# Un-normalised keys read channel-major in a gated delta rule, with the norm in the decay table and the query transposes one gate unit later

## The chip, the cores and the metric

The kernel runs on one core of one Trainium2 chip. The metric is the device time of one execution in microseconds (us): the median of 3 runs was 921.76 us (921.55 to 922.35). "Lower" is better. The profile shows one execution, with its own time beside its span.

## The reference, cut to what matters

The program computes two transformer blocks on 256 tokens of width 1024. The change lies in the second one, in the gated delta rule (8 heads, key and value width 128; `w_in_2` gives queries, keys and values through a short convolution and a SiLU). In the reference:

```python
gq = l2_normalize(gq) * (GDN_HEAD_K ** -0.5)
gk = l2_normalize(gk)
beta = jax.nn.sigmoid(g_b)
...
g_cum = jnp.cumsum(g, axis=-1)
decay = jnp.where(incl, jnp.exp(g_cum[..., :, None] - g_cum[..., None, :]), 0.0)
k_beta = k * beta[..., None]
a_mat = jnp.where(strict, einsum('bhnid,bhnjd->bhnij', k_beta, k) * decay, 0.0)
sol = triangular_solve(a_mat + I, concat([v * beta, k_beta * exp(g_cum)]))
qk = jnp.where(incl, einsum('bhnid,bhnjd->bhnij', q, k) * decay, 0.0)
```

`a_mat` is called A here and `qk` is called P. Both have the plain key k on one side, multiplied by the 1/norm of its token, and k_beta or q on the other. The kernel takes chunks of 128 tokens, so there are NT = 2 chunks of 8 heads.

## The kernel before, in words

Almost all the work is weight streaming on TensorE (PE). `weight_units` cuts every weight matrix into units of 128 x 2048 floats. For each unit SyncE (SP) loads `w_raw`, ScalarE (ACT) rounds it to `w_hi` (`unit_hi`, L399), VectorE (DVE) subtracts to get `w_lo` (`unit_lo`, L405), and PE does three matmuls per piece (L455, L456, L457 in `unit_mm`): high by high, low by high, high by low. A unit of form "A" has 24 matmuls of 512 columns. Three slots hold `w_hi`, four hold `w_raw` and `w_lo`. ACT may write the `w_hi` of a unit when the unit three before it is done on PE (`unit_done`), and it is two units ahead: `gate_tick(q)` (L2207 on ACT, L2422 on DVE) makes the split of the unit two after gate unit q, and, for even q from 6, handles the tanh and the product of the gate that was finished. All of this stands in an order written out by hand for every engine; each engine takes its own list strictly in that order and waits on semaphores.

The gate units around the change are ga0 to ga3 and gb0 to gb3 (each pair of units fills one pair of PSUM banks), then the units of `out2`. Between them stands the delta rule:

- `tok_pe` (L1577, transposes at L1583) turns queries, keys and values from channel-major `qkvT` to token-major `qh`, `khat`, `vb`; `tok_act` copies them out of PSUM.
- `tok_scale_dve` (L1617) has 8 steps of 128 x 1024: 0 and 1 multiply the keys by 1/norm (`khat`, L1625), 2 and 3 make `kb` = `khat` * beta (L1628), 4 and 5 scale the queries (L1630), 6 and 7 multiply the values by beta (L1633).
- `back_pe` (L1638, transposes at L1649) turns `khat`, `kb` and `qh` back to channel-major, 4 groups of 4 transposes each, and `back_act` (L1652, L1656) copies each group to `khT` or `kbqT`.
- `DT` is the decay table, key token on the partitions, query token along the row. `dt_act` (L1664, L1670) takes its exponentials. `kdec_dve` (L1673) multiplies `khat` by its last column.
- `ap_pe` (L1679, matmuls at L1685) makes A (k = 0) and P (k = 1) in the four `aux` banks, `ap_dve` (L1688, L1694) multiplies by `DT` into `APT`.
- When A is there, SP writes it to DRAM and reads its 16 x 16 diagonal blocks back (`blocks_in_sp`, L1737). `blocks_dve` (L1761) solves them with 30 small dependent DVE instructions. SP writes them out and reads the inverse back as `Um` (`blocks_out_sp`, L1745; the second half also waits for P), and `inv_first_pe` and `inv_pe` (L1792, L1809) go on from there, with POOL making `Bt` from A (`inv_pool`, L1773, L1782).

The orders of before, from the code at L2229, L2440 and L2663, side by side:

- PE: ga0, ga1, ga2; value transposes; `khat` transposes; ga3 parts 0 to 2; `kb` transposes; ga3 part 3; A; `qh` transposes; gb0; P; gb1, gb2, gb3; inverse.
- ACT: value copies (`tok_act` 8 to 11); `khat` copies; `dt_act` 2 and 3; `kb` copies; `gate_tick(7)` (w_hi of gb1); `qh` copies; `gate_tick(8)` (w_hi of gb2, tanh of ga3); `gate_tick(9)` (w_hi of gb3); `gate_tick(10)`.
- DVE: scale steps 0 to 3; `gate_tick(6)` (w_lo of gb0, gate of ga1); steps 4 and 5; `kdec`; two memsets for the blocks; four A products; `gate_tick(7)` (w_lo of gb1); steps 6 and 7; `gate_tick(8)` (w_lo of gb2, gate of ga3); `blocks_dve`; `gate_tick(9)` (w_lo of gb3); four P products; `gate_tick(10)` (w_lo of the first unit of out2, gate of gb1).

```python
            if u and not q:
                act.wait_ge(w_loaded[u % RAW_SLOTS], 16 * (u // RAW_SLOTS + 1))
                if u >= SPLIT_SLOTS:
                    act.wait_ge(unit_done, u - SPLIT_SLOTS + 1)
```

Of the kernel before, what the change touches and what calls it, by code (L numbers as in the profile page):

```python
# [188 lines left out]
def build_program(nc, w, consts, small, rel, out):  # L189
# [3 lines left out]
    with ctx:  # L193
# [130 lines left out]
        khT = sb("khT", [P, NT, GH, P], at=a1)  # L324
        kbqT = sb("kbqT", [P, NT, 2, GH, P], at=a1)
# [1291 lines left out]
        def tok_scale_dve(dve, k):  # L1617

            n = k % 2
            if k == 0:  # L1620
                dve.wait_ge(tok_rms, 2)
                dve.wait_ge(tok_copied, 8)
                dve.wait_ge(g2_eg, 2)
            if k < 2:
                dve.tensor_tensor(khat[:, n], khat[:, n], per_head(hrms[:, 20 + 8 * n:28 + 8 * n]), ALU.mult).then_inc(tok_done, 1)  # L1625
            elif k < 4:
                dve.wait_ge(tok_done, n + 1)
                dve.tensor_tensor(kb[:, n], khat[:, n], per_head(BETA[:, n, :]), ALU.mult).then_inc(tok_done, 1)  # L1628
            elif k < 6:
# [6 lines left out]
        BACK = [(kind, n, g) for kind in range(3) for n in range(NT) for g in range(2)]  # L1636

        def back_pe(pe, b):  # L1638
# [4 lines left out]
            if b >= 4:  # L1643
                pe.wait_ge(back_copied, b - 3)
            if kind == 2:
                pe.wait_ge(a_done, b - 7)
            src = (khat, kb, qh)[kind]
# [4 lines left out]
        def back_act(act, b):  # L1652
            kind, n, g = BACK[b]
            act.wait_ge(back_mm, b + 1)
            dst = khT[:, n, 4 * g:4 * g + 4, :] if kind == 0 else kbqT[:, n, kind - 1, 4 * g:4 * g + 4, :]
# [16 lines left out]

        def kdec_dve(dve):  # L1673
            dve.wait_ge(dt_done, 2)
# [4 lines left out]
        def ap_pe(pe, k, b):  # L1679

            n, g = b // 2, b % 2
            pe.wait_ge(back_copied, 8 + 4 * k)
            for hh in range(4):
                h = 4 * g + hh
                i = pe.matmul(aux[b][:, hh * P:(hh + 1) * P], khT[:, n, h, :], kbqT[:, n, k, h, :], start=True, stop=True)  # L1685
            i.then_inc((ap_mm, pa_mm)[k], 1)

        def ap_dve(dve, k, b):  # L1688
# [3 lines left out]
            dve.wait_ge(dt_done, b + 1)  # L1692
# [175 lines left out]
        def res_pe(pe, k):  # L1868

            for g in range(2):  # L1870
# [10 lines left out]
                if k == 3:  # L1881
                    pe.wait_ge(r_copied, 4 + g + 1)
                    heads(pe, R_BANK[g], g, lambda h, hh: (kbqT[:, 1, 0, h, :], S1[:, h, :])).then_inc(x_mm, 1)
                if k == 4:
                    pe.wait_ge(x_scaled, g + 1)
                    heads(pe, R_BANK[g], g, lambda h, hh: (kbqT[:, 1, 1, h, :], S1[:, h, :])).then_inc(qs_mm, 1)
# [198 lines left out]
        def _(act):  # L2085
# [144 lines left out]
            for b in range(8, 12):  # L2230
                tok_act(act, b)
            for b in range(4):
                back_act(act, b)
            for b in range(2, 4):
                dt_act(act, b)
            for b in range(4, 8):
                back_act(act, b)
            gate_tick(7)
            for b in range(8, 12):
# [49 lines left out]
        def _(dve):  # L2289
# [153 lines left out]
            for k in range(4):  # L2443
# [300 lines left out]
```

## Time and profile before

| what | value |
|---|---|
| median of 3 runs | 921.76 us (921.55 to 922.35) |
| the profiled execution's own time | 921.96 us |
| its span | 920.1 us |
| PE matmul busy | 897.4 us, 98% |
| DVE busy | 575.2 us, 63% |
| ACT busy | 511.8 us, 56% |
| POOL busy | 89.6 us, 10% |

The span is the time from the first to the last instruction; the execution's own time has 1.9 us around it. Busy time is the sum over an engine's instructions. Matmuls are pipelined and their ends are modelled, so on PE the start of the next instruction tells more than the length of one. In a timeline a number in brackets is how long the engine sat idle before the row, and what it waited for.

### The profile page before, as it was taken

The page shows a single profiled execution, that of the slowest core. Times are in us where ns is not written, and L with a number is a line of the kernel's source. Part 1 is how long each engine was busy: PE and PEld are TensorE (multiplying, and loading weights), DVE is VectorE, ACT ScalarE, POOL GpSimd, SP SyncE. Part 2 cuts the span into 40 slices and gives each one's busy share as a digit, 9 for nine tenths or more (in the row PEclk, how much of TensorE's full clock was granted, in tenths as well). Part 3 has the DMA queues.
Part 4 walks back from the last instruction along what each step waited for, and adds up shares of the span by engine and source line. Part 5 has one row for each costly group of instructions (what it writes and reads, how often), then busy time and mean ns, then how long its engine had stood idle before and what let it go on. Part 6 is the DMA issues. An engine that isn't in the chain of part 4 may idle for free.

```text
span 920.1 us, 14611 instructions
## 1 busy us (share of the span) xinstructions
PE 897.4 (98%) x5672; PEld 797.0 (87%) x5672; DVE 575.2 (63%) x899; ACT 511.8 (56%) x932; POOL 89.6 (10%) x111
## 2 busy tenths in 40 slices
PE   6999999999999999999999999999999999999998
PEld 6998977888899998887778989988899799998886
DVE  5455656664676664445656998889846676665333
ACT  4466666664665554335557668787255465554330
POOL 0010000000000000001000412241152101000000
PEclk9999999999999999999999999999999999999999
DMA  9756333464455566555364544454430456555552
GB/s 341 254 183 230 107 124 108 148 226 92 146 175 184 183 207 185 195 202 195 107 214 138 184 139 141 134 164 157 99 143 1 131 190 184 184 183 183 184 189 84
DMA packets 110395, 152.22 MB, mean 165 GB/s; under 512 B 6752, under 2 KB 68344, under 8 KB 109944
## 3 DMA queue, kind: packets, MB, share of 16 engines
q1 hardware_dynamic: 110328, 151.31, 50.7%
q8 instruction: 45, 0.74, 0.3%
q14 instruction: 22, 0.18, 0.1%
HBM read 147.99 MB, written 3.30 MB: 164 GB/s over the span
## 4 chain that ended last, share of the span: by engine, by line
issue 48%; PE 34%; DVE 9%; ACT 4%; POOL 2%; DVEq 1%; DMA 1%; POOLq 1%; ACTq 0%; SPq 0%
PE acc L455 4%; PE acc L469 4%; PE acc L467 4%; PE acc L468 4%; PE acc L457 4%; PE acc L456 4%; DVE s_w_lo L405 3%; ACT s_w_hi L399 1%; PE acc L495 1%; DVE s_qkvT L1522 1%; PE acc L497 1%; PE acc L496 1%; DMA s_w_raw<-in_w_out 1%; ACT s_relu_i L1445 1%; POOL s_rstd L636 1%
## 5 line engine op out<-in xcount | busy, mean ns | idle before, releaser
L405 DVE TENSOR_TENSOR s_w_lo<-s_w_raw,s_w_hi 128x2048 fp32r<-128x2048 f32 (+1 forms) x198 | 312.2, 1594 | 176.5 <-ACT s_w_hi L399 176.2
L399 ACT ACTIVATE s_w_hi<-s_w_raw 128x2048 fp32r<-128x2048 f32 (+1 forms) x198 | 262.7, 1345 | 148.6 <-PE acc L457 102.3
L467 PE MATMUL acc<-s_h_hi,s_w_hi 128*128 128x256 f32 x800 | 229.1, 286 | 0.8 <-DVE s_h_lo L690 0.8
L469 PE MATMUL acc<-s_h_hi,s_w_lo 128*128 128x256 f32 x800 | 227.3, 284 | 0.0
L468 PE MATMUL acc<-s_h_lo,s_w_hi 128*128 128x256 f32 x800 | 227.3, 284 | 0.0
L467 PEld LDWEIGHTS acc<-s_h_hi,s_w_hi 128*128 128x128 f32 x800 | 154.5, 193 | 1.6 <-issue 1.2
L468 PEld LDWEIGHTS acc<-s_h_lo,s_w_hi 128*128 128x128 f32 x800 | 154.6, 193 | 0.3
L469 PEld LDWEIGHTS acc<-s_h_hi,s_w_lo 128*128 128x128 f32 x800 | 154.4, 193 | 0.0
L457 PE MATMUL acc<-s_w_hi,s_hid_lo 128*128 128x512 f32 x224 | 88.3, 394 | 0.0
L456 PE MATMUL acc<-s_w_lo,s_hid_hi 128*128 128x512 f32 x224 | 87.8, 392 | 0.0
L455 PE MATMUL acc<-s_w_hi,s_hid_hi 128*128 128x512 f32 x224 | 86.9, 388 | 0.0
L455 PE MATMUL acc<-s_w_hi,s_h_hi 128*128 128x512 f32 x176 | 70.7, 402 | 0.8 <-DVE s_w_lo L405 0.7
L457 PE MATMUL acc<-s_w_hi,s_h_lo 128*128 128x512 f32 x176 | 68.7, 390 | 0.0
L456 PE MATMUL acc<-s_w_lo,s_h_hi 128*128 128x512 f32 x176 | 68.6, 390 | 0.0
L1082 ACT ACTIVATE s_hid_r<-acc 128x512 f32<-128x512 f32 x32 | 19.2, 600 | 69.5 <-PE acc L469 62.4
L456 PEld LDWEIGHTS acc<-s_w_lo,s_hid_hi 128*128 128x128 f32 x224 | 42.0, 188 | 9.8
L455 PEld LDWEIGHTS acc<-s_w_hi,s_hid_hi 128*128 128x128 f32 x224 | 42.1, 188 | 9.3
L457 PEld LDWEIGHTS acc<-s_w_hi,s_hid_lo 128*128 128x128 f32 x224 | 42.1, 188 | 8.3
L1509 POOL TENSOR_TENSOR s_qkvT<-s_qkvT,s_cprod 128x255 f32<-128x255 f32 (+2 forms) x36 | 29.4, 817 | 133.1 <-ACT s_cprod L1498 129.7
L455 PEld LDWEIGHTS acc<-s_w_hi,s_h_hi 128*128 128x128 f32 x176 | 33.0, 188 | 9.6 <-issue 2.4
L495 PE MATMUL acc<-s_w_hi,s_h_hi 128*128 128x512 f32 x96 | 38.7, 403 | 2.4 <-DVE s_h_lo L715 2.3
L457 PEld LDWEIGHTS acc<-s_w_hi,s_h_lo 128*128 128x128 f32 x176 | 33.0, 188 | 7.2
(323 smaller groups left out, 1429.1 us busy)
## 6 DMA issues: line engine op xcount, KB each, us to landing
s_w_raw<-in_w_in SPq DMA_DIRECT2D x43, 1024.0 KB, 5.2
s_w_raw<-in_w_ff SPq DMA_DIRECT2D x32, 1024.0 KB, 5.2
s_w_raw<-in_w_mlp_up SPq DMA_DIRECT2D x16, 1024.0 KB, 5.5
s_w_raw<-in_w_mlp_down SPq DMA_DIRECT2D x16, 1024.0 KB, 5.0
s_w_raw<-in_w_out SPq DMA_DIRECT2D x8, 1024.0 KB, 5.1
s_w_raw<-in_w_mk SPq DMA_DIRECT2D x4, 1024.0 KB, 5.4
s_w_raw<-in_w_mv SPq DMA_DIRECT2D x4, 1024.0 KB, 5.0
s_w_raw<-in_w_mq SPq DMA_DIRECT2D x4, 1024.0 KB, 5.0
```

The costliest lines, as they stand in the source:

```text
L399: act.activation(w_hi[u % SPLIT_SLOTS][:, cs], w_raw[u % RAW_SLOTS][:, cs], ACT.Copy).then_inc(w_hi_done, 4 if q is None else 1)
L405: dve.tensor_tensor(w_lo[u % RAW_SLOTS][:, cs], w_raw[u % RAW_SLOTS][:, cs], w_hi[u % SPLIT_SLOTS][:, cs].bitcast(F32), ALU.subtract).then ...
L455: pe.matmul(o, hi[:, k, ts], wh[:, cs], start=q["first"] and kk == 0, stop=False)
L456: pe.matmul(o, hi[:, k, ts], wl[:, cs], start=False, stop=False)
L457: i = pe.matmul(o, lo[:, k, ts], wh[:, cs], start=False, stop=q["last"] and kk == 3)
L467: pe.matmul(o, wh[:, cs], hi[:, k, :], start=k == 0, stop=False)
L468: pe.matmul(o, wh[:, cs], lo[:, k, :], start=False, stop=False)
L469: i = pe.matmul(o, wl[:, cs], hi[:, k, :], start=False, stop=k == KC - 1)
L495: pe.matmul(o, hi[:, k, ts], wh[:, cs], start=r["first"] and kk == 0, stop=False)
L496: pe.matmul(o, hi[:, k, ts], wl[:, cs], start=False, stop=False)
L1082: act.activation(hid_r[:, j % 2, :], hid_bank(tag, j)[:], ACT.Relu).then_inc(relu_done, 1)
L1509: i = pool.tensor_tensor(qkvT[:, c, d:S], qkvT[:, c, d:S], cprod[:, j % 2, tap, 0:S - d], ALU.add)
```

## The change

The keys that A and P read are no longer normalised and transposed back: the matmuls take the key channels of `qkvT` directly, and the 1/norm of the key's token is multiplied into the rows of `DT` (two new DVE instructions of 128 x 1024, `dt_rows_dve`). `khat` therefore stays un-normalised; `kdec` gets the norm from `DT`, and `kb` gets it from a product 1/norm * beta of 128 x 16 made once. `khT` is gone; `kbqT` becomes two tiles with a gap that keeps the key channels of `qkvT` from being overwritten. The four groups of transposes and four PSUM copies of `khat` are gone. The `qh` transposes move on PE from before gb0 to after it, the P matmuls from after gb0 to after gb1. On DVE the query scaling moves behind the A products. On ACT `dt_act` 2 and 3 move ahead of the `kb` copies; the `qh` copies stay where they were, between `gate_tick(7)` and `gate_tick(8)`.

```diff
-        khT = sb("khT", [P, NT, GH, P], at=a1)
-        kbqT = sb("kbqT", [P, NT, 2, GH, P], at=a1)
+        kbqT0 = sb("kbqT0", [P, 2, GH, P], at=a1)
+        sb("under_k", [P, GH * S], at=a1)
+        kbqT = [kbqT0, sb("kbqT1", [P, 2, GH, P], at=a1)]
...
+                dve.tensor_tensor(gate8[:, 1, :], hrms[:, 20:36], gate8[:, 7, :], ALU.mult)
+                dve.drain()
             if k < 2:
-                dve.tensor_tensor(khat[:, n], khat[:, n], per_head(hrms[:, 20 + 8 * n:28 + 8 * n]), ALU.mult).then_inc(tok_done, 1)
+                dve.tensor_tensor(kb[:, n], khat[:, n], per_head(g16[1][:, n, :]), ALU.mult).then_inc(tok_done, 1)
             elif k < 4:
-                dve.wait_ge(tok_done, n + 1)
-                dve.tensor_tensor(kb[:, n], khat[:, n], per_head(BETA[:, n, :]), ALU.mult).then_inc(tok_done, 1)
-            elif k < 6:
                 dve.tensor_tensor(qh[:, n], qh[:, n], per_head(hrms[:, 36 + 8 * n:44 + 8 * n]), ALU.mult).then_inc(tok_done, 1)
...
-        BACK = [(kind, n, g) for kind in range(3) for n in range(NT) for g in range(2)]
+        BACK = [(kind, n, g) for kind in range(2) for n in range(NT) for g in range(2)]
...
-            if b >= 4:
-                pe.wait_ge(back_copied, b - 3)
-            if kind == 2:
-                pe.wait_ge(a_done, b - 7)
-            src = (khat, kb, qh)[kind]
+            if kind == 1:
+                pe.wait_ge(a_done, b - 3)
+            src = (kb, qh)[kind]
...
+        def dt_rows_dve(dve):
+
+            for n in range(NT):
+                dve.wait_ge(dt_done, 2 * n + 2)
+                dve.tensor_tensor(DT[:, n], DT[:, n], per_head(hrms[:, 20 + 8 * n:28 + 8 * n]), ALU.mult)
+            dve.drain()
+
         def kdec_dve(dve):
-            dve.wait_ge(dt_done, 2)
...
-            pe.wait_ge(back_copied, 8 + 4 * k)
+            pe.wait_ge(back_copied, 4 + 4 * k)
...
-                i = pe.matmul(aux[b][:, hh * P:(hh + 1) * P], khT[:, n, h, :], kbqT[:, n, k, h, :], start=True, stop=True)
+                i = pe.matmul(aux[b][:, hh * P:(hh + 1) * P], qkvT[:, GH + h, n * P:(n + 1) * P], kbqT[n][:, k, h, :], start=True, stop=True)
...
-            dve.wait_ge(dt_done, b + 1)
...
 ACT:
+            for b in range(2, 4):
+                dt_act(act, b)
             for b in range(4):
                 back_act(act, b)
-            for b in range(2, 4):
-                dt_act(act, b)
+            gate_tick(7)
             for b in range(4, 8):
-                back_act(act, b)
-            gate_tick(7)
-            for b in range(8, 12):
                 back_act(act, b)
             for q in (8, 9, 10):
                 gate_tick(q)
...
 DVE:
-            for k in range(4):
+            for k in range(2):
                 tok_scale_dve(dve, k)
             gate_tick(6)
-            for k in (4, 5):
-                tok_scale_dve(dve, k)
+            dt_rows_dve(dve)
             kdec_dve(dve)
             blocks_unit_dve(dve)
             for b in range(4):
                 ap_dve(dve, 0, b)
+            for k in (2, 3):
+                tok_scale_dve(dve, k)
             gate_tick(7)
-            for k in (6, 7):
+            for k in (4, 5):
                 tok_scale_dve(dve, k)
             gate_tick(8)
             blocks_dve(dve)
...
 PE:
+            mm("ga", 3, parts=[0, 1, 2])
             for b in range(4):
-                back_pe(pe, b)
-            mm("ga", 3, parts=[0, 1, 2])
-            for b in range(4, 8):
                 back_pe(pe, b)
             mm("ga", 3, parts=[3])
             for b in range(4):
                 ap_pe(pe, 0, b)
-            for b in range(8, 12):
+            mm("gb", 0)
+            for b in range(4, 8):
                 back_pe(pe, b)
-            mm("gb", 0)
+            mm("gb", 1)
             for b in range(4):
                 ap_pe(pe, 1, b)
-            mm("gb", 1, 2, 3)
+            mm("gb", 2, 3)
             inv_first_pe(pe, 0)
```

## Rows read from the trace of the kernel before

**Rows 1.** The page: TensorE's busy time, and its granted clock in 40 slices.
```profile
PE 897.4 (98%) x5672; PEld 797.0 (87%) x5672; DVE 575.2 (63%) x899; ACT 511.8 (56%) x932; POOL 89.6 (10%) x111
...
PEclk9999999999999999999999999999999999999999
```

**Rows 2.** Waits of TensorE, whole span: us in total, times, longest.
```profile
PE aux L671 <- DVE s_xn L660: 7.3, 1, 7.3
PE acc L495 <- DVE s_h_lo L715: 2.3, 3, 1.1
```

**Rows 3.** Timeline of TensorE, 615 to 670 us: start, length, what, [idle before].
```profile
624.11 1.91 PE L1583 MATMUL aux<-s_cst,s_qkvT 128*128 128x128 f32 x16
626.50 2.23 PE L1649 MATMUL aux<-s_cst,s_khat 128*128 128x128 f32 x16 [0.48 <-DVE s_khat L1625]
628.48 0.48 PE L455 MATMUL acc<-s_w_hi,s_h_hi 128*128 128x512 f32 x1
...
635.83 3.73 PE L1685 MATMUL aux<-s_kbqT,s_khT 128*128 128x128 f32 x32
639.40 1.91 PE L1649 MATMUL aux<-s_cst,s_qh 128*128 128x128 f32 x16
641.06 0.48 PE L455 MATMUL acc<-s_w_hi,s_h_hi 128*128 128x512 f32 x1
...
646.62 3.73 PE L1685 MATMUL aux<-s_kbqT,s_khT 128*128 128x128 f32 x32
650.11 0.48 PE L455 MATMUL acc<-s_w_hi,s_h_hi 128*128 128x512 f32 x1
...
661.11 0.39 PE L455 MATMUL acc<-s_w_hi,s_h_hi 128*128 128x512 f32 x1
...
666.60 1.06 PE L1799 MATMUL aux<-s_cst,s_Um 128*128 128x128 f32 x8
```

**Rows 4.** Timeline of ScalarE, 615 to 745 us.
```profile
640.03 2.07 ACT L1656 ACTIVATE s_kbqT<-aux 128x512 f32<-128x512 f32 x4 [2.83 <-PE aux L1649]
641.96 1.94 ACT L399 ACTIVATE s_w_hi<-s_w_raw 128x2048 fp32r<-128x2048 f32 x1
...
671.27 1.91 ACT L399 ACTIVATE s_w_hi<-s_w_raw 128x2048 fp32r<-128x2048 f32 x1 [0.88 <-DMA s_w_raw<-in_w_out]
```

**Rows 5.** Timeline of VectorE, 615 to 745 us.
```profile
625.22 2.36 DVE L1625 TENSOR_TENSOR s_khat<-s_khat,s_hrms 128x1024 f32<-128x1024 f32 x2 [0.19 <-issue]
...
644.67 2.29 DVE L405 TENSOR_TENSOR s_w_lo<-s_w_raw,s_w_hi 128x2048 fp32r<-128x2048 f32 x1
...
648.26 0.17 DVE L1768 TENSOR_TENSOR s_gpost<-s_junk 128x15 f32<-128x15 f32 x1
...
650.69 1.15 DVE L1770 TENSOR_TENSOR s_junk<-s_junk,s_gpost 128x55 f32<-128x55 f32 x1
...
658.45 2.29 DVE L405 TENSOR_TENSOR s_w_lo<-s_w_raw,s_w_hi 128x2048 fp32r<-128x2048 f32 x1
...
673.29 3.01 DVE L405 TENSOR_TENSOR s_w_lo<-s_w_raw,s_w_hi 128x2048 fp32r<-128x2048 f32 x1 [1.07 <-ACT s_w_hi L399]
```

**Rows 6.** Timeline of SyncE's DMA issues; below it, L1753's landing times.
```profile
662.35 1.17 SPq L1753 DMA_DIRECT2D s_Um<-blk_u_dram  x2
...
DMA to landing us min/median/max: 4.1/4.6/5.1
```

**Rows 7.** Timeline of POOL (GpSimd), 615 to 670 us.
```profile
650.43 2.58 POOL L1782 TENSOR_TENSOR s_Bt<-s_APT,s_cst 128x512 f32<-128x512 f32 x2 [26.27 <-PE aux L1685]
```

**Rows 8.** Timeline of TensorE, 0 to 30 us: pace of matmuls after the kernel's start.
```profile
12.08 0.41 PE L468 MATMUL acc<-s_h_lo,s_w_hi 128*128 128x256 f32 x1
12.29 0.41 PE L469 MATMUL acc<-s_h_hi,s_w_lo 128*128 128x256 f32 x1
...
17.11 0.28 PE L468 MATMUL acc<-s_h_lo,s_w_hi 128*128 128x256 f32 x1
17.23 0.28 PE L469 MATMUL acc<-s_h_hi,s_w_lo 128*128 128x256 f32 x1
```

More of the change, by code:

```diff
@@ L1654, in back_act @@
             act.wait_ge(back_mm, b + 1)
-            dst = khT[:, n, 4 * g:4 * g + 4, :] if kind == 0 else kbqT[:, n, kind - 1, 4 * g:4 * g + 4, :]
+            dst = kbqT[n][:, kind, 4 * g:4 * g + 4, :]
             act.activation(dst, aux[b % 4][:].rearrange("p (h s) -> p h s", h=4), ACT.Copy).then_inc(back_copied, 1)
@@ L1882, in res_pe @@
                     pe.wait_ge(r_copied, 4 + g + 1)
-                    heads(pe, R_BANK[g], g, lambda h, hh: (kbqT[:, 1, 0, h, :], S1[:, h, :])).then_inc(x_mm, 1)
+                    heads(pe, R_BANK[g], g, lambda h, hh: (kbqT[1][:, 0, h, :], S1[:, h, :])).then_inc(x_mm, 1)
                 if k == 4:
                     pe.wait_ge(x_scaled, g + 1)
-                    heads(pe, R_BANK[g], g, lambda h, hh: (kbqT[:, 1, 1, h, :], S1[:, h, :])).then_inc(qs_mm, 1)
+                    heads(pe, R_BANK[g], g, lambda h, hh: (kbqT[1][:, 1, h, :], S1[:, h, :])).then_inc(qs_mm, 1)
                 if k == 5:
```

## The prediction

> **What bounds the kernel now.** I read the page first: PE is busy 98% of the span [rows 1], so an instruction taken off PE is worth its time, unless something else then arrives too late. The waits of PE come next: outside the kernel's start no single one is above 1.1 us [rows 2], so no other engine is a broad bound; the question is how far behind PE each follows in this stretch. That is read from the timelines of the stretch, one engine after another. On PE the kb, A, qh, gb0, P, gb1, gb2, gb3 steps follow without a gap from 628.48 to the inverse at 666.60, and the only stall is 0.48 us ahead of the khat transposes [rows 3]. On DVE the reader is to look at the order: w_lo of gb2 at 644.67, the block solve from 648.26, w_lo of gb3 only behind it, at 658.45 [rows 5]. It ends at 658.45 + 2.29 = 660.74, and PE starts gb3 at 661.11. So DVE follows PE with 0.37 us to spare: a second bound runs beside the first.
>
> **What comes off PE.** Sixteen transposes take 641.06 - 639.40 = 1.66 us from start to start [rows 3]. The value transposes start at 624.11, so ga3 can follow at 625.77 in place of 628.48: 2.71 us earlier, of which 1.66 are the khat transposes and the rest the 0.48 us wait, its half-way wait for the second khat and the latency. ga3 needs its w_lo, which DVE ended just before the khat scaling began at 625.22 [rows 5]. The kb transposes then stand behind 18 matmuls, at about 630.0; kb is made from 625.22 plus the small product, two steps taking 2.36 us [rows 5], so by 627.9. The small product of 128 x 16 with its drain has no row. The nearest is the 128 x 15 one of 0.17 us [rows 5]; I take 0.25 us, with ends 0 and 2.1, since up to 2.1 us are covered by those 18 matmuls. A starts at 635.83 - 2.71 = 633.12, and gb0 at 639.40 - 2.71 = 636.69.
>
> The A and P matmuls read another tile of the same shape, in runs of 128 floats as before. The nearest rows are A itself at (639.40 - 635.83) / 32 = 0.112 us each and the transposes that read `qkvT` at 0.104 [rows 3]. I take 0.112, no change; the lower end is 64 x 0.008 = 0.5 us of gain, and for the other end I allow 0.5 us of loss.
>
> **What is added on DVE.** Two products of 128 x 1024 on DT, 2.36 us by the khat rows [rows 5], in place of two on khat: nothing in the sum. They stand ahead of kdec and the A products, where the query scaling stood, and the query scaling goes behind A. DVE's own list, from 625.5 on: kb 2.3, w_lo of gb0 2.2, gate of ga1 1.2, DT 2.3, kdec 1.2, memsets 0.5, and from 635.3 the four A products of 0.6, the last on PE's heels: to 637.7. Then qh 2.3, w_lo of gb1 2.2, values 2.3: DVE is ready for w_lo of gb2 at 644.5. (A step counts start to start: 1.15 for 128 x 1024 and 0.6 for 128 x 512 by the first of [rows 5], 2.2 for a w_lo of 2.29 long.) If each added DVE step were 1 us dearer this would still be covered, as the next part shows. On SP nothing is added; A leaves for DRAM some 2.5 us earlier, and no one waits for it: its blocks were back in time for 648.26 and are now needed at 650.4.
>
> **What the moved query transposes cost.** They now start when gb0 is done: 636.69 + (646.62 - 641.06) = 642.25, against 639.40 before. That is 2.85 us later, although PE is ahead. On ACT the four qh copies come ahead of w_hi of gb2. Before, this w_hi started 641.96 - 639.40 = 2.56 us after the transposes began [rows 3, 4], so now at 644.81. DVE's w_lo starts 673.29 - 671.27 = 2.02 us after a w_hi starts when it waits for it [rows 4, 5]: at 646.83, against 644.67 before. So DVE, ready at 644.5, idles 2.3 us, and everything on its list behind this is late by 646.83 - 644.67 = 2.16 us. That is: the solve starts at 648.26 + 2.16 = 650.42, w_lo of gb3 at 658.45 + 2.16 = 660.61, ending at 662.90.
>
> PE: qh transposes to 643.91, gb1 (half of 661.11 - 650.11, 5.50) to 649.41, P (3.49, 646.62 to 650.11) to 652.90, gb2 to 658.40. There it would be 2.71 us ahead of before, and it waits until about 663.0 for w_lo of gb3: 4.6 us idle. All of the gain is spent and 1.9 us more. gb3 ends near 668.55, against 666.60.
>
> **Who comes last at the inverse.** The solved blocks go out behind the solve, Um is asked for at 662.35, and its faster landing time of 4.1 us puts it at 666.45, with PE arriving at 666.60 [rows 3, 6]. All these hang on the solve, so they move by 2.16: 668.61. Behind it SP sends the next weights of out2 after the P products on DVE, ACT waits for them at 671.27 and DVE at 673.29 [rows 4, 5]: this chain is late by the same 2.16, and it feeds the first levels of the inverse. I find nothing behind it that would take the delay up: from there to the end PE is again the bound, with waits of at most 1.1 us.
>
> **Sum.** -2.71 off PE, +4.87 of new waiting: +2.16 us. The profiled execution took 921.96 us, 0.20 above the median of 921.76, so its sum is 924.1 and the median 923.9; I say 924.0. About 0.2% (1.8 us) is what a measurement of this kernel can tell from no change. Bounds of this case: the matmul price (0.5 either way, though only what stands ahead of the query transposes, half of it, counts), the ScalarE and VectorE latencies (0.2), the unknown in who comes last (0.3): 923.3 to 924.8.
>
> **The clock.** The 4.6 us pause is longer than any wait but the first, 7.3 us [rows 2]. After that first one, 256-column matmuls start 0.21 us apart, and near 17 us 0.12 us apart [rows 8], which is the pace of the lower and of the upper level (1.2 and 2.4 GHz), while the granted clock of the page shows the full 2.4 GHz in every slice [rows 1]. So the page's line is no witness for it, and no row says what a 4.6 us pause does in mid-kernel.
> The Trainium skill, "TensorE: Matmul & The Clock Gate", Part 1, states that an idle array falls to 1.2 GHz and only sustained matmuls lift it again. By that rule the pause could cost more than itself; by the rows the waits up to 1.1 us left the pace alone.
>
> **Rivals.**
> 1. The pause lowers the clock. For it speaks the start [rows 8]; against it that the start's slow stretch followed a longer pause. Price: gb3's 5.5 us at 0.21/0.12 of their time would be 9.6, so up to 4.1 us; at least 1.5 if part of it runs slow; I take 2.5. Time 926.5. It decides once the pause alone is long enough, which no row here bounds between 1.1 and 7.3. Chance 0.20.
> 2. No difference: the solve gets shorter. One of its small instructions takes 1.15 us where its kind takes 0.2 [rows 5], while POOL makes Bt from 650.43, at the end of P [rows 7]; POOL makes two of them, and I take two such losses of 0.95, together 1.9 us. Now P ends at 652.9 and the solve runs from 650.4, so they meet again; but if they meet less, up to 1.9 us go, w_lo of gb3 comes at 661.0 and the time is 922.1. A smaller delay of DVE than I read, by qh copies that overlap better, ends there too. Chance 0.15.
> 3. Faster: the w_lo of gb3 is there in time and PE keeps its lead. The place is DVE's step from w_lo of gb2 to the solve. PE reaches gb3 at 658.40, so the solve must start by 658.40 - 0.1 - 2.29 - 10.19 = 645.8, not at 650.4, which needs w_hi of gb2 before the query copies. The price is -2.71 us, time 919.1. For it speaks only that DVE has 2.3 us of idle time to give; against it the written order. Chance 0.07.
>
> **How the numbers follow.** The forecast has 0.58. Of it 0.13 lies within 0.2% of before (its sum is only 0.4 us beyond), 0.45 above. Slower: 0.45 + 0.20 = 0.65. Same: 0.13 + 0.15 = 0.28. Faster: 0.07. The range leaves out rival 3, the part of rival 2 nearest to no change and the dearest part of rival 1: 922.7 to 927.0.
>
> **What would show it.** The kb transposes on PE near 630.0, A near 633.1, the query transposes near 642.3; w_hi of gb2 on ACT near 644.8; on DVE an idle time of about 2.3 us ahead of w_lo of gb2 near 646.8, put down to ACT, and the solve near 650.4. The decisive row: PE waiting about 4.6 us for DVE's w_lo ahead of the first matmul of gb3, near 663.0. Its 24 matmuls show the clock: 0.23 us apart at the upper level, about 0.43 at the lower. If gb3 starts near 658.4 with no wait, the forecast is wrong and rival 3 holds. If the solve takes about 8.3 in place of 10.2 us, rival 2. If DVE isn't idle ahead of w_lo of gb2, the query copies aren't what delays it, and the step on DVE's own list was mis-sized.

## The result: 2.6 us slower, and the profile after

| | before | after |
|---|---|---|
| median of 7 runs each | 922.05 us (921.55 to 922.78) | 924.68 us (924.53 to 926.34) |
| the profiled execution | 921.96 us | 924.53 us |
| its span | 920.1 us | 922.7 us |

The ratio is 1.003 (95% interval 1.0021 to 1.004): +2.63 us, a small difference but clear of the noise. Ratios here are always to runs of the kernel before that were taken beside it. Lines of the kernel after are one to four higher or lower than those of before: L455 is L456, L405 is L406, L399 is L400; the back transposes L1649 are L1647, A and P are L1689, the solve is L1771 and L1773.

**The page after**, against [rows 1]: TensorE has 16 instructions and 2.9 us less to do, in a longer span, and its clock line again shows nothing.

```profile
PE 894.5 (97%) x5656; PEld 794.1 (86%) x5656; DVE 574.2 (62%) x900; ACT 509.6 (55%) x928; POOL 88.8 (10%) x111
...
PEclk9999999999999999999999999999999999999999
```

**Waits of TensorE after** (total, times, longest), against [rows 2]: one line is new in second place.

```profile
PE aux L672 <- DVE s_xn L661: 7.2, 1, 7.2
PE acc L456 <- DVE s_w_lo L406: 5.0, 2, 4.3
```

**Timeline of TensorE after**, against [rows 3]. Up to gb2 everything is where the removed transposes put it, and then it stands still.

```profile
629.86 1.91 PE L1647 MATMUL aux<-s_cst,s_kb 128*128 128x128 f32 x16
...
633.00 3.73 PE L1689 MATMUL aux<-s_kbqT,s_qkvT 128*128 128x128 f32 x32
...
642.02 1.91 PE L1647 MATMUL aux<-s_cst,s_qh 128*128 128x128 f32 x16
...
649.24 3.73 PE L1689 MATMUL aux<-s_kbqT,s_qkvT 128*128 128x128 f32 x32
...
662.78 0.79 PE L456 MATMUL acc<-s_w_hi,s_h_hi 128*128 128x512 f32 x1 [4.33 <-DVE s_w_lo L406]
663.37 0.63 PE L457 MATMUL acc<-s_w_lo,s_h_hi 128*128 128x512 f32 x1
...
665.50 0.45 PE L456 MATMUL acc<-s_w_hi,s_h_hi 128*128 128x512 f32 x1
665.79 0.40 PE L457 MATMUL acc<-s_w_lo,s_h_hi 128*128 128x512 f32 x1
...
669.69 1.03 PE L1802 MATMUL aux<-s_cst,s_Um 128*128 128x128 f32 x8
```

A starts at 633.00 (before 635.83). gb3 starts at 662.78 (before 661.11). The second comes 0.59 us after the first, then the matmuls start 0.43 us apart, five intervals from 663.37 to 665.50, and then 0.23: 0.43 is about half the pace, that of the lower of the two clock levels. The inverse starts at 669.69 against 666.60, 3.09 us late.

**ScalarE, VectorE after**, against [rows 4, 5]: the query copies, the w_hi behind them, and what VectorE makes of it.

```profile
642.66 2.07 ACT L1654 ACTIVATE s_kbqT<-aux 128x512 f32<-128x512 f32 x4 [8.31 <-PE aux L1647]
644.59 1.94 ACT L400 ACTIVATE s_w_hi<-s_w_raw 128x2048 fp32r<-128x2048 f32 x1
```

```profile
642.06 2.35 DVE L1633 TENSOR_TENSOR s_vb<-s_vb,s_gate 128x1024 f32<-128x1024 f32 x2
646.62 2.29 DVE L406 TENSOR_TENSOR s_w_lo<-s_w_raw,s_w_hi 128x2048 fp32r<-128x2048 f32 x1 [2.21 <-ACT s_w_hi L400]
...
650.21 0.17 DVE L1771 TENSOR_TENSOR s_gpost<-s_junk 128x15 f32<-128x15 f32 x1
...
653.23 1.20 DVE L1773 TENSOR_TENSOR s_junk<-s_junk,s_gpost 128x60 f32<-128x60 f32 x1
654.50 1.18 DVE L1771 TENSOR_TENSOR s_gpost<-s_junk 128x63 f32<-128x63 f32 x1
...
660.43 2.29 DVE L406 TENSOR_TENSOR s_w_lo<-s_w_raw,s_w_hi 128x2048 fp32r<-128x2048 f32 x1
...
675.36 2.29 DVE L406 TENSOR_TENSOR s_w_lo<-s_w_raw,s_w_hi 128x2048 fp32r<-128x2048 f32 x1
```

VectorE is ready at 644.41 and gets its w_hi at 646.6. From there to gb3 each step has the length it had before, and two instructions of the solve are long as before (1.20 and 1.18 us, before 1.15 and 1.18). Between 659 and 669 us the view of windows (length, busy PE, PEld, DVE, ACT, POOL with counts, granted clock, DMA share, GB/s) does show the clock, at 0.83 of 2.4 GHz as the mean of both levels:

```profile
659.00:669.00 10.00, 6.22 (x21) 5.01 (x22) 9.15 (x14) 0.00 (x0) 0.00 (x0) 0.83 0.47 111
```

**Where the delay settles.** The eight transposes of Um that close the first inverse start at 682.44 before and 684.91 after, +2.47; the profiled executions differ by 2.57. So 0.62 us of the 3.09 come back inside the inverse, and behind it the kernel only keeps what it has. What comes back: before, VectorE's w_lo at 673.29 took 3.01 us [rows 5] and TensorE then waited 0.40 for VectorE; after, the w_lo at 675.36 takes 2.29 and that wait is gone. TensorE's timelines, two rows of before and one of after:

```profile
676.78 1.08 PE L1818 MATMUL aux<-s_Tm,s_Bt 128*128 128x64 f32 x8 [0.40 <-DVE s_Tm L1858]
...
682.44 1.04 PE L1799 MATMUL aux<-s_cst,s_Um 128*128 128x128 f32 x8
```

```profile
684.91 1.04 PE L1802 MATMUL aux<-s_cst,s_Um 128*128 128x128 f32 x8
```

In all the kernels of the next section but e6 the two go together: a w_lo of 2.84 to 3.28 us there and the wait of 0.40 (before, e1, e3, e5, e9), or a w_lo of 2.29 and no such wait (after and the others).

### The profile page after: what moved, and what is told of

The parts are those of the page before. It is cut to its first block, busy times and chain, and to the rows that moved or that the text cites. A ratio compares the mean times of both kernels' runs of the same rounds, so it can differ in the third digit from the quotient of the medians.

```text
span 922.7 us, 14566 instructions
## 1 busy us (share of the span) xinstructions
PE 894.5 (97%) x5656; PEld 794.1 (86%) x5656; DVE 574.2 (62%) x900; ACT 509.6 (55%) x928; POOL 88.8 (10%) x111
## 4 chain that ended last, share of the span: by engine, by line
issue 47%; PE 36%; DVE 9%; ACT 3%; POOL 2%; POOLq 1%; DMA 1%; DVEq 1%; ACTq 0%
PE acc L456 5%; PE acc L458 5%; PE acc L457 5%; PE acc L470 4%; PE acc L469 4%; PE acc L468 4%; DVE s_w_lo L406 3%; ACT s_w_hi L400 1%; PE acc L496 1%; DVE s_qkvT L1523 1%; PE acc L498 1%; PE acc L497 1%; PE aux L1821 1%; ACT s_relu_i L1446 1%; POOL s_rstd L637 1%
## 5 line engine op out<-in xcount | busy, mean ns | idle before, releaser
L406 DVE TENSOR_TENSOR s_w_lo<-s_w_raw,s_w_hi 128x2048 fp32r<-128x2048 f32 (+1 forms) x198 | 311.5, 1590 | 177.8 <-ACT s_w_hi L400 177.3
L400 ACT ACTIVATE s_w_hi<-s_w_raw 128x2048 fp32r<-128x2048 f32 (+1 forms) x198 | 262.7, 1345 | 138.9 <-PE acc L458 90.2
L456 PE MATMUL acc<-s_w_hi,s_hid_hi 128*128 128x512 f32 x224 | 86.9, 388 | 0.0
L456 PE MATMUL acc<-s_w_hi,s_h_hi 128*128 128x512 f32 x176 | 71.4, 406 | 5.1 <-DVE s_w_lo L406 5.0
L456 PEld LDWEIGHTS acc<-s_w_hi,s_hid_hi 128*128 128x128 f32 x224 | 42.1, 188 | 9.3
L456 PEld LDWEIGHTS acc<-s_w_hi,s_h_hi 128*128 128x128 f32 x176 | 33.4, 190 | 14.4 <-DVE s_w_lo L406 5.3
```

The source lines that it names most:

```text
L400: act.activation(w_hi[u % SPLIT_SLOTS][:, cs], w_raw[u % RAW_SLOTS][:, cs], ACT.Copy).then_inc(w_hi_done, 4 if q is None else 1)
L406: dve.tensor_tensor(w_lo[u % RAW_SLOTS][:, cs], w_raw[u % RAW_SLOTS][:, cs], w_hi[u % SPLIT_SLOTS][:, cs].bitcast(F32), ALU.subtract).then ...
L456: pe.matmul(o, hi[:, k, ts], wh[:, cs], start=q["first"] and kk == 0, stop=False)
```

## Experiments

The theory: 2.71 us come off TensorE, but w_hi of gb2 stands behind the moved query copies on ScalarE, so the solve and w_lo of gb3 come 2 us later; the pause that this opens puts TensorE's clock down for a moment. Rivals: the keys' part costs or gains by itself; the clock costs nothing; the loss comes from somewhere behind the inverse.

Every kernel is the one after with the edits shown, except e4 and e11, which start from before. "Closing row" is the row of the last section, the Um transposes behind the first inverse; its shift against the 682.44 of before is set beside the profiled execution's own time less 921.96.

| kernel | median, us | ratio (95%) | solve starts | pause ahead of gb3 | inverse starts | closing row | profiled time |
|---|---|---|---|---|---|---|---|
| after | 924.68 | 1.003 (1.0021 to 1.004) | 650.21 | 4.33 | 669.69 | +2.47 | +2.57 |
| e1 split before copies | 922.00 | 0.9998 (0.9989 to 1.0007) | 648.28 | 2.01 | 666.60 | 0.00 | +0.18 |
| e2 pause filled, long | 926.90 | 1.005 (1.0038 to 1.0063) | 650.82 | filled | 672.15 | +4.94 | +5.05 |
| e3 keys alone | 922.04 | 1.0 (0.9991 to 1.0009) | 648.43 | none | 666.90 | +0.31 | +0.37 |
| e4 move alone | 927.66 | 1.0067 (1.0054 to 1.0079) | 653.12 | 4.34 | 672.87 | +5.66 | +5.68 |
| e5 pause filled, short | 924.14 | 1.0022 (1.0012 to 1.0032) | 650.25 | 0.45 | 668.68 | +2.08 | +2.25 |
| e6 both orders | 926.33 | 1.0051 (1.0032 to 1.007) | 645.66 | none | 663.78 | +4.28 | +4.25 |
| e7 e6 and POOL late | 918.70 | 0.9963 (0.9951 to 0.9974) | 645.67 | none | 663.73 | -3.49 | -3.26 |
| e8 POOL late | 922.51 | 1.0003 (0.9994 to 1.0011) | 650.59 | 2.39 | 668.43 | +1.22 | +1.18 |
| e9 values in inverse | 919.69 | 0.9972 (0.9961 to 0.9983) | 645.78 | none | 663.88 | -2.75 | -2.62 |
| e10 e9 and POOL late | 918.94 | 0.9961 (0.9949 to 0.9974) | 645.96 | none | 664.02 | -3.19 | -2.96 |
| e11 before, three orders | 921.60 | 0.9994 (0.9985 to 1.0003) | 647.81 | none | 666.21 | -1.00 | -0.85 |
| e12 values alone | 926.06 | 1.0041 (1.0028 to 1.0054) | 650.30 | 4.33 | 671.22 | +4.01 | +4.10 |

The before medians beside them were 921.93, 922.19 and 922.10 us (21, 20 and 17 runs). The last two columns agree within 0.24 us in every row: nothing behind the first inverse makes a difference, and that rival falls at once.

The profiled executions don't reach this stage at the same moment. The value transposes, which no edit touches, start at 624.11 in before, 624.00 in after, 624.35, 624.61, 624.49, 624.15 and 624.04 in e1 to e5, 624.00, 624.00 and 624.38 in e6 to e8, and 624.12, 624.30, 623.74 and 624.10 in e9 to e12. So some 0.4 us between times of two kernels in this table (0.6 for e2) can come from ahead of the stage; lengths and pauses within one kernel don't have this error.

### e1: w_hi of gb2 ahead of the query copies

```diff
             gate_tick(7)
+            gate_tick(8)
             for b in range(4, 8):
                 back_act(act, b)
-            for q in (8, 9, 10):
+            for q in (9, 10):
```

> The changed kernel with one edit on ScalarE: the split and tanh step that holds w_hi of gb2 goes ahead of the four query copies. Theory (the query copies hold w_hi of gb2, that holds VectorE, and with it the solve and w_lo of gb3): VectorE's 2.2 us of idle time ahead of w_lo of gb2 goes, the solve starts at about 647.9 in place of 650.2, the pause of TensorE ahead of gb3 falls from 4.3 to about 2.2 us, and if the shorter pause leaves the clock alone, gb3 runs at 0.23 us a matmul: 921.2 to 922.2 us. If the clock still falls: 1.2 more. Rival (VectorE's own list sets the solve's start): no change, 924.7.

VectorE's timeline of e1, then TensorE's:

```profile
644.70 2.28 DVE L406 TENSOR_TENSOR s_w_lo<-s_w_raw,s_w_hi 128x2048 fp32r<-128x2048 f32 x1
...
648.28 0.17 DVE L1771 TENSOR_TENSOR s_gpost<-s_junk 128x15 f32<-128x15 f32 x1
```

```profile
660.80 0.50 PE L456 MATMUL acc<-s_w_hi,s_h_hi 128*128 128x512 f32 x1 [2.01 <-DVE s_w_lo L406]
...
666.60 1.06 PE L1802 MATMUL aux<-s_cst,s_Um 128*128 128x128 f32 x8
```

VectorE's 2.2 us of idling are gone, and with them the whole loss: the inverse starts at 666.60, the very time of before. The gain of the keys doesn't show either, because w_lo of gb3 comes at the same time as before and TensorE waits 2.01 us for it. The inverse can't start sooner either, since Um hangs on the solve: gb3's last matmul starts at 666.14, 0.46 us ahead of the inverse, where these matmuls are 0.23 us apart. This is the query copies' place shown, by undoing it alone.

### e3 and e4: each part of the change by itself

e3 takes the kernel after and puts the query transposes back ahead of gb0, P ahead of gb1, and on VectorE the query scaling ahead of the DT rows (ScalarE's list stays as it is); e4 takes the kernel before and changes only TensorE's order:

```diff
 e3, PE
+            for b in range(4, 8):
+                back_pe(pe, b)
             mm("gb", 0)
-            for b in range(4, 8):
-                back_pe(pe, b)
-            mm("gb", 1)
             for b in range(4):
                 ap_pe(pe, 1, b)
-            mm("gb", 2, 3)
+            mm("gb", 1, 2, 3)
 e3, VectorE
             gate_tick(6)
+            for k in (2, 3):
+                tok_scale_dve(dve, k)
             dt_rows_dve(dve)
...
                 ap_dve(dve, 0, b)
-            for k in (2, 3):
-                tok_scale_dve(dve, k)
```

```diff
 e4, PE, on the kernel before
+            mm("gb", 0)
             for b in range(8, 12):
                 back_pe(pe, b)
-            mm("gb", 0)
+            mm("gb", 1)
             for b in range(4):
                 ap_pe(pe, 1, b)
-            mm("gb", 1, 2, 3)
+            mm("gb", 2, 3)
```

> The changed kernel with the move undone: query transposes ahead of gb0 and P ahead of gb1 on TensorE, query scaling ahead of the DT rows on VectorE; the un-normalised keys stay. Theory (the move is what costs): the solve starts at about 648.0, no pause ahead of gb3, and the 2.7 us gained on TensorE go mostly into waiting for the A products ahead of the query transposes (from about 636.6 to 638.2 and between the groups): 921.3 to 922.0 us. Rival (the new DT products or the matmuls on the other tile cost the time): still about 924.

> The kernel before with only TensorE's order changed: query transposes behind gb0, P behind gb1; normalised keys and their transposes stay. Theory: query transposes at 644.96, w_hi of gb2 at about 647.5, w_lo of gb2 at 649.5, the solve at 653.1 (4.9 late), TensorE pauses about 4.6 us ahead of gb3 and the clock falls there (1.2): 926.9 to 928.0 us. Rival (the move is hidden, since VectorE has idle time before the solve): 922 to 923.

TensorE's timeline of e3, then VectorE's and TensorE's of e4:

```profile
638.82 2.42 PE L1647 MATMUL aux<-s_cst,s_qh 128*128 128x128 f32 x16 [1.61 <-DVE s_APT L1697]
...
666.90 1.07 PE L1802 MATMUL aux<-s_cst,s_Um 128*128 128x128 f32 x8 [0.21 <-DMA s_Um<-blk_u_dram]
```

```profile
649.53 2.29 DVE L405 TENSOR_TENSOR s_w_lo<-s_w_raw,s_w_hi 128x2048 fp32r<-128x2048 f32 x1 [4.73 <-ACT s_w_hi L399]
```

```profile
665.69 0.79 PE L455 MATMUL acc<-s_w_hi,s_h_hi 128*128 128x512 f32 x1 [4.34 <-DVE s_w_lo L405]
```

The keys alone make no difference (1.0, 0.9991 to 1.0009): TensorE is early, waits 1.61 us for the A products, and the query transposes behind them take 2.42 us in place of 1.91. gb3 starts at 661.02 in place of 661.11, right behind its w_lo (ready at 660.90), and the inverse then waits 0.21 us for Um. The move alone costs 5.7 us. In it w_lo of gb2 is 649.53 - 644.67 = 4.86 us late [rows 5]; in the whole change 646.62 - 644.67 = 1.95. The difference of 2.9 us is the removed transposes (2.71 by the prediction, and gb0 starting 0.2 earlier than that). So the two parts don't simply add up: taking work off TensorE is worth nothing alone, and makes up for more than half of the move's price when both are made.

### e5 and e2: the pause filled with matmuls

Between gb2 and gb3 stand nine (e5) or eighteen (e2) matmuls of 256 columns from a constant tile of zeros into gb2's accumulator. They add zeros and do nothing else:

```diff
-            mm("gb", 2, 3)
+            mm("gb", 2)
+            for i in range(9):
+                pe.matmul(acc[...][:, 0:S], ident(), cst[:, C_ZERO:C_ZERO + S], start=False, stop=False)
+            mm("gb", 3)
```

> The changed kernel with 18 extra matmuls of 256 columns, identity by zeros, added into an accumulator of gb2/gb3 between gb2 and gb3, so that TensorE works through most of its pause (about 3.8 of 4.3 us); the sum is unchanged. Theory (the pause lowers the clock, which costs 6 matmuls x 0.2 us = 1.2): gb3's matmuls all start 0.23 us apart, granted clock 1.00 in the stretch, 923.2 to 923.7 us, faster although work is added. Rival (the slow pace has another cause, such as data or DMA traffic in that stretch): 924.5 or more, the first six matmuls of gb3 at 0.43.

> As the run with 18 extra matmuls, which took 7.6 us (0.42 each, twice what was allowed for) and so lengthened the pause, but with 9: about 3.8 us of the 4.3 us pause. Theory (the pause lowers the clock): gb3 starts when it did, near 662.8, all its matmuls 0.23 us apart, 923.2 to 923.7 us. Rival: no change from the changed kernel's 924.7, the first six matmuls of gb3 at 0.43 us.

TensorE's timeline of e2, then of e5:

```profile
658.89 7.93 PE L2682 MATMUL acc<-s_cst 128*128 128x256 f32 x36
```

```profile
658.32 4.04 PE L2682 MATMUL acc<-s_cst 128*128 128x256 f32 x18
662.82 0.50 PE L456 MATMUL acc<-s_w_hi,s_h_hi 128*128 128x512 f32 x1 [0.45 <-DVE s_w_lo L406]
663.15 0.40 PE L457 MATMUL acc<-s_w_lo,s_h_hi 128*128 128x512 f32 x1
...
668.19 0.39 PE L458 MATMUL acc<-s_w_hi,s_h_lo 128*128 128x512 f32 x1
668.68 1.06 PE L1802 MATMUL aux<-s_cst,s_Um 128*128 128x128 f32 x8
```

e2 is a failed experiment: each of its matmuls became two instructions and took 0.42 us, twice what I had allowed for, so the filling itself ran over the pause to 666.5 and the time can't be set against that of after. e5 has the right size. gb3 starts where it did (662.82 against 662.78), its matmuls are 0.23 us apart from the second on (the first interval is 0.33), the granted clock between 659 and 669 us is 1.00 where after has 0.83, and the inverse starts 1.01 us earlier than after. So the half pace is caused by the idle pause, and its price at the inverse is 1.0 us. TensorE itself lost 1.3: its gb3 ends at 668.42 (the last start and 0.23) in place of 669.69, and then it waits some 0.25 us for Um, which hangs on the solve. In the total the price is less, and e5 missed its forecast of 923.2 to 923.7: the closing row gains 0.39 and the median 0.5 us (924.14 against 924.68), because with the inverse back at this time the 0.40 us wait for VectorE is back too. Each of the two medians has its own runs of before; the ratios 1.0022 and 1.003 lie just inside each other's intervals, so the gain in the total rests on the closing row more than on them.

### e8: POOL's Bt behind the solve

The first Bt products on POOL wait until the solve is done:

```diff
                         pool.wait_ge(pa_mm, 4)
+                        if n == 0 and g == 0:
+                            pool.wait_ge(blk_done, 1)
```

> The changed kernel with only this: POOL's first two Bt products wait for the end of the solve. Theory (two of the solve's instructions lose 1 us each to POOL, and everything behind the solve hangs on it): the solve takes about 8.3 us, gb3 starts at 660.9 in place of 662.8, the pause falls to 2.4 us and the clock stays up: 921.4 to 922.6 us. Rival (the long instructions have another cause): no change, 924.7.

TensorE's timeline of e8:

```profile
661.22 0.50 PE L456 MATMUL acc<-s_w_hi,s_h_hi 128*128 128x512 f32 x1 [2.39 <-DVE s_w_lo L406]
...
662.25 0.56 PE L457 MATMUL acc<-s_w_lo,s_h_hi 128*128 128x512 f32 x1
662.61 0.63 PE L458 MATMUL acc<-s_w_hi,s_h_lo 128*128 128x512 f32 x1
...
665.60 0.45 PE L456 MATMUL acc<-s_w_hi,s_h_hi 128*128 128x512 f32 x1
```

The solve goes from 650.59 to 658.87, 8.28 us, in place of 10.22: no instruction in it takes over 0.23 us. So POOL's two products of 128 x 512 cost VectorE 1.94 us in the solve, and 2 us of the pause with them. The Trainium skill, "SBUF — State Buffer", section "SBUF: two separate sides", describes this as an exclusive lock on a port pair that VectorE and GpSimd share, held for the whole instruction; the run agrees, with two instructions stretched by about 0.95 us each. The loss of the change is thus gone by another way than e1's (1.0003, 0.9994 to 1.0011). The clock fell here too, later and after a pause of only 2.39 us, which I had not expected (0.83 between 659 and 669 us, as in after). This is the profile of the slowest of e8's 11 runs, 923.14 us; the four fastest, at 921.50 to 922.00, have a granted clock of 0.999 to 1.00 over the whole run where it has 0.998, so it needn't have fallen in them.

### e6: two orders for a gain, which failed

e1's edit, and the values' scaling moved from ahead of the solve to behind the P products, so that the solve starts 2.3 us earlier:

```diff
             gate_tick(7)
-            for k in (4, 5):
-                tok_scale_dve(dve, k)
             gate_tick(8)
             blocks_dve(dve)
             gate_tick(9)
             for b in range(4):
                 ap_dve(dve, 1, b)
+            for k in (4, 5):
+                tok_scale_dve(dve, k)
```

> The changed kernel with w_hi of gb2 ahead of the query copies on ScalarE, and on VectorE the scaling of the values (2.3 us) moved from before the solve to behind the P products. Theory (after the first edit the solve's start is set by VectorE's own list, 2.3 us of which are the values): the solve starts near 645.6, w_lo of gb3 ends near 658.0 against TensorE's arrival at 658.5, Um lands near 663.6: no pause, and TensorE's 2.7 us are kept: 919.0 to 919.8 us. Rival 1 (the blocks come back from DRAM too late, or Um does): a wait ahead of the solve or the inverse, 920.5 to 921.5. Rival 2 (the next chain behind, the second weight unit of out2, takes up the gain): 921 or more with the wait inside the inverse.

TensorE's timeline of e6 in the inverse, and its windows:

```profile
663.78 1.03 PE L1802 MATMUL aux<-s_cst,s_Um 128*128 128x128 f32 x8
...
667.74 1.10 PE L1834 MATMUL aux<-s_Yb,s_Um 128*128 128x64 f32 x8 [0.62 <-ACT s_Yb L1850]
...
670.29 1.94 PE L1821 MATMUL aux<-s_Tm,s_Bt 128*128 128x64 f32 x8 [0.55 <-DVE s_Tm L1861]
```

```profile
669.00:679.00 10.00, 9.45 (x49) 9.34 (x49) 4.22 (x6) 3.25 (x5) 3.04 (x3) 0.56 0.41 150
679.00:689.00 10.00, 9.93 (x69) 9.70 (x69) 3.42 (x5) 4.45 (x9) 2.54 (x2) 0.75 0.00 0
```

The stage came out as planned: solve at 645.66, no pause ahead of gb3, inverse at 663.78, 2.82 us earlier than before. Then the forecast failed: of its rivals the second comes nearest, 921 or more with a wait inside the inverse, but not for its reason. TensorE had two more waits, 0.62 and 0.55 us, and from 670.29 on eight matmuls of 64 columns took 1.8 to 1.9 us instead of 1.0, until about 684. The inverse became 22.94 us long (663.78 to 686.72) against 15.84 before. A gain of 2.8 us turned into a loss of 4.1, most of it at the lower clock level. The next section's e7 shows how much: it starts the inverse within 0.05 us of e6 and has the same rows without the two waits. Against it e6 is 1.5 us late at 670.29 and 7.8 at the closing row (686.72 against 678.95), so the slower pace is 6.3 us of it.

### e7, e9 and e10: what took the clock down in e6

e7 is e6 with e8's edit. e9 is e1 with the values scaled inside the first inverse, one half behind each of its two levels, where VectorE has time, and POOL where it was; e10 is e9 with e8's edit. In the first forecast below, "the same" means e6.

```diff
 e9, beside e1's edit and the removal ahead of the solve
                     gate_norm_dve(dve, l - FIRST - 1)
+                    tok_scale_dve(dve, 4 + l - FIRST - 1)
...
+                    if g == 0:
+                        pe.wait_ge(tok_done, 5)
                     pe.wait_ge(u_copied, u_event(0, LEVELS, g))
```

> The same, and POOL's first two Bt products wait until the solve is done, so that they don't meet it. Theory: the solve takes 8.3 in place of 10.2 us, but TensorE is already the bound, so no more than 0.3 us: 918.8 to 919.8 us. Rival (VectorE is still the bound after the two orders): 1 us or more below the run without this edit.

> As the run with both orders (926.3 us, its TensorE at half clock from about 669 to 684 us, behind two waits of 0.6 us among the first small matmuls of the inverse), but the values are scaled later still, one half after each of two levels of the first inverse, so that VectorE reaches the gates of gb1 and gb3 2.3 us earlier. POOL's Bt still meets the solve. Theory (the two waits in the inverse, which come from VectorE's late gates, take the clock down, and nothing else is wrong with the two orders): no wait above 0.4 us there, the clock up, 918.3 to 919.3 us. Rival (POOL's Bt meeting the solve is what matters): 922 or more, as before.

> The fastest version so far (both orders and the late Bt, 918.7 us) with the values scaled inside the inverse. Theory (that version is bound by TensorE through the stage): within 0.4 us of 918.7. Rival (VectorE's list still costs it): 0.5 us or more below.

VectorE's timeline of e7; TensorE's window of e7 and of e9:

```profile
653.94 2.29 DVE L406 TENSOR_TENSOR s_w_lo<-s_w_raw,s_w_hi 128x2048 fp32r<-128x2048 f32 x1
```

```profile
669.00:679.00 10.00, 9.93 (x89) 9.60 (x89) 6.08 (x8) 4.79 (x10) 7.54 (x5) 1.00 0.20 74
```

```profile
669.00:679.00 10.00, 9.60 (x85) 9.29 (x84) 8.29 (x8) 5.31 (x9) 8.92 (x5) 1.00 0.42 153
```

e7 is the fastest: 918.70 us, 0.9963 (0.9951 to 0.9974) of before, 3.5 us below it and some 6 below the kernel after. Its inverse starts as early as e6's but takes 15.22 us (663.73 to 678.95), with one wait of 0.34 us and the upper clock throughout. e9 keeps POOL's collision and still holds the clock, at 919.69 us, a little above what I had expected. So the collision by itself is not what brought the clock down in e6, and by e7 neither is the place of the values. What e6 has over both is the lateness of VectorE behind the P products: it starts the next w_lo at 662.73, e7 at 660.81 and e9 at 660.57. The two waits come with it, and neither e7 nor e9 has them. The forecast for e7 allowed 0.3 us against e6 and the difference is 7.6, so its rival's number came true, by the clock that neither of them named. e10 doesn't differ from e7 (both reach the closing row 3.38 us ahead of before, counted from the value transposes): with POOL out of the way it doesn't matter where the values stand.

### e11 and e12: are the orders enough, and which of them

e11 gives the kernel before the same three orders as e7. e12 is the kernel after with the values behind P, and nothing else.

> The kernel before, normalised keys and all, with the three new orders only: w_hi of gb2 ahead of the query copies, values behind the P products, POOL's first Bt behind the solve. Theory (TensorE was the bound before; the orders only keep what the un-normalised keys take off TensorE): 921.2 to 922.2 us, no change, so that the 3.3 us gained by the fastest version come from the keys. Rival (the orders are worth it by themselves): 919.5 or less.

> The changed kernel with only the values moved behind the P products. Theory (ScalarE's w_hi of gb2 behind the query copies sets the solve's start, not VectorE's list): VectorE's idle time ahead of w_lo of gb2 shrinks by nothing, it grows from 2.2 to about 2.2 plus 2.3 less the values' step, w_lo of gb2 still starts at 646.6, the solve still at 650.2, 924.3 to 925.3 us. Rival (VectorE's list sets it): the solve 2.2 us earlier, about 922.

e11 makes no difference that can be told (0.9994, 0.9985 to 1.0003). Its solve then waits 2.27 us for the blocks of A to come back from DRAM and starts at 647.81, and TensorE has no time to give. VectorE's timeline of e11:

```profile
647.81 0.17 DVE L1768 TENSOR_TENSOR s_gpost<-s_junk 128x15 f32<-128x15 f32 x1 [2.27 <-DMA s_junk<-blk_a_dram]
```

 So e7 needs both, the orders and the change: of its 3.5 us the orders alone give at most 1.0 (e11's closing row, 0.4 of which come from ahead of the stage), and what the kernel after has over before gives the rest. That this is the work taken off TensorE is argued from the 2.71 us; no run has the keys and the orders without the moved query transposes.

In e12 the stage is as expected, TensorE's timeline:

```profile
662.87 0.79 PE L456 MATMUL acc<-s_w_hi,s_h_hi 128*128 128x512 f32 x1 [4.33 <-DVE s_w_lo L406]
...
668.16 0.63 PE L456 MATMUL acc<-s_w_hi,s_h_hi 128*128 128x512 f32 x1
668.58 0.51 PE L457 MATMUL acc<-s_w_lo,s_h_hi 128*128 128x512 f32 x1
```

The values' place doesn't matter while w_hi of gb2 is late (VectorE then idles 4.44 us in place of 2.21, and w_lo comes at 646.72). But the time is 926.06 us, above what I expected. The pause is the 4.33 us of the kernel after to the hundredth, yet the half pace lasts twelve intervals instead of five, and the inverse starts at 671.22, 1.53 later. No run explains this.

## Why the prediction was right, step by step

The forecast was 924.0 us and slower, the measured median 924.68, within the range of 922.7 to 927.0. Of the 0.68 us between them 0.29 are the base, since before's median is 922.05 over seven runs and the forecast stood on 921.76. The profiled execution's sum was forecast at 924.1 and came to 924.5.

| step | predicted | measured |
|---|---|---|
| `kb` transposes | 630.0 | 629.86 |
| A | 633.1 | 633.00 |
| query transposes | 642.3 | 642.02 |
| VectorE ready for w_lo of gb2 | 644.5 | 644.41 |
| w_hi of gb2 | 644.8 | 644.59 |
| its w_lo, and idle ahead of it | 646.8, 2.3 | 646.62, 2.21 |
| solve | 650.4 | 650.21 |
| w_lo of gb3 | 660.6 | 660.43 |
| PE: gb3, and pause ahead of it | 663.0, 4.6 | 662.78, 4.33 |
| inverse | 668.6 | 669.69 |

- **What comes off TensorE** was right: 0.1 to 0.3 us more came off than the 2.71. The matmuls that read `qkvT` cost what A and P cost before: both rows are 3.73 us for 32.
- **What is added on VectorE** was right to be counted as nothing: the DT rows take 2.35 us, and e1 shows VectorE on time behind them. The small product takes 0.25 us from its start to the next, 0.18 of it busy (0.25 taken).
- **The moved query transposes** were the cause, as said. e1 removes this alone and the loss is gone; e4 has it alone and costs 5.7 us. Every later step of VectorE is 1.95 to 1.98 us late where 2.16 was said.
- **Who comes last at the inverse** was right as to the solve. Two places show it: e5, without the clock's part, starts the inverse at 668.68, where 668.61 was said, and in e1 and e5 TensorE stands 0.46 and 0.49 us between gb3's last matmul and the inverse in place of 0.23. The sum itself has a slip: 668.61 against 666.60 is 2.01 us, not the 2.16 that it adds: by its own rows Um had been there 0.15 us ahead of TensorE before (666.45 and 666.60).
- **The clock** is the term that was mis-sized. The forecast's sum has it at nothing, and I took rival 1 as another outcome, with 0.20 and a price of 2.5 us, at least 1.5; in fact it came true beside the forecast and was cheaper than its lower bound. Its price at the inverse is 1.0 us (e5), of which 0.4 to 0.6 reach the end. The reading of [rows 8] was right in that the page's clock line is no witness; the windows of 10 us do show it (0.83). The start's pace gives the price per matmul roughly (0.21 for 0.12 there, 0.43 for 0.23 here), not how long it lasts.
  The Trainium skill, "TensorE: Matmul & The Clock Gate", Part 1, says that an idle array falls to 1.2 GHz and sustained matmuls lift it again. The runs agree: half pace after the idle 4.33 us, and full pace where the same time was filled with matmuls (e5).
- **Nothing behind the inverse takes the delay up** was wrong by 0.6 us: the inverse itself did. VectorE's w_lo of 3.01 us [rows 5] and the 0.40 us wait behind it were part of before's time and went away when the stage shifted. That the sum came out so near is in part luck, because the two mis-sized terms nearly cancel: 2.16 were forecast; 1.98 of shift, 3.09 - 1.98 = 1.1 more at the inverse from the clock, less 0.6 given back make 2.5, and 2.57 was measured.
- **Rival 2** did not come true, since the solve met POOL again (1.20 and 1.18 us), but its price was right: e8 takes the collision away and gets 1.94 us where 1.9 was said, and a median of 922.51 where 922.1 was said. **Rival 3** had its condition right: the solve had to start by 645.8 and w_hi of gb2 to come ahead of the query copies. In e6, e7, e9 and e10 it does so, at 645.66 to 645.96, and the pause is gone; the time of e7 and e10 (918.7, 918.9) is near the 919.1 that was said, while in e6 the clock took it away. e1 has only one of the two and gains nothing.

**Left open.** How long the array stays at the lower level isn't explained: kernels with the same pause had five (after) or twelve (e12) slow intervals in their profiled executions, and the kernel after itself ran five times at 924.5 to 924.8 and twice at 926.0 and 926.3, with no profile of the latter. Their granted clock over the whole run is on record, though: 0.996 against 0.998 in the five. As an estimate, 0.002 of 923 us is 1.8 us, the size of the difference in time, so it is most likely the clock's price that varies between executions of one kernel. That the waits of 0.62 and 0.55 us took e6's clock down is argued from e7 and e9, which lack them; no run changed them alone.

## What to carry to other kernels

Where engines take lists written out by hand, follow what the moved instruction's *consumer copies* stand ahead of on the next engine: here four PSUM copies in front of a weight split cost 2 us although the engine that was relieved was the bound. Work taken off the bounding engine pays only when the second bound moves too, so look for it in the same stage and shift it in the same change; here the keys gave nothing, the orders at most 1 us, and the whole change with the orders 3.5. And a pause of some us in dense matmul work isn't priced at its own length alone: look at the pace of the matmuls behind it.

## What the runs showed of the hardware

- The clock fell after a pause of 2.39 us with dense 512-column matmuls around it (e8, and only after four of them had run at full pace again), while it held after one of 2.01 us in e1's profile. Each is one execution, and e1's slowest run, 923.11 us, has a granted clock of 0.996, so this gives no bound. In e6 it fell among 64-column matmuls with waits of 0.34, 0.62 and 0.55 us, and stayed low for most of 14 us; e9, with 0.34 and 0.40, held it.
- With the same kernel the cost varies: the six runs of e6 lie between 923.05 and 929.99 us at granted clocks of 0.996 to 0.987, the slower the lower; those of e7, which keeps the clock (0.998 to 1.00), between 918.48 and 919.05.
- A float matmul of 256 columns with the float identity as weights becomes two instructions and takes 0.42 us (e2: 7.58 us for 18), nearly as long as two of the 0.23 us matmuls of 512 columns on rounded operands (fp32r).
- Two POOL products of 128 x 512 that read SBUF stretched two small VectorE instructions by 0.95 us each, whatever their size: one of 128 x 15 took 1.16 us in e6, one of 128 x 63 took 1.18 us in the kernel after. In that kernel the two products run from 653.05 to 655.60 us, and the two stretched instructions end at 654.43 and 655.68, close to where the first and the second product end if each takes half of the 2.55 us. Behind the solve (e8) the same two products meet VectorE's w_lo and P products, and there it is POOL that is slower: 4.47 us for the two in place of 2.55, with w_lo at 2.29 and the P products at 2.48 as ever.
